# Bias products in four 32-row groups, and the spatial product of a gMLP layer split around the next V product

## The edit

V and S biases become products of 32 rows. The rows that hold the bias are copied to partitions 32, 64 and 96 by six small DMAs, and four biases, one in each group of 32 rows and each for another bank, are issued ahead of the four products that they start. A batch therefore claims four banks and waits for all four before its first bias. The spatial product of one head over four blocks now fills one bank with one bias of 512 columns; its eight heads are cut in two halves, and behind each half stands one half of the V product of the next tile. VectorE's order follows it (`spatial` in halves with half of `v_norm` behind each, `norm("f1", g - 1)` after them), and ScalarE scales V ahead of the squares of the residual and runs the next tile's V GELUs right behind the U GELUs. The sample's spatial product uses 64 rows in its bias too.

```diff
@@ -730,24 +730,30 @@
                 norm_stat(after, order[-1])
             over(thirds, ("dm", l, LAST, order[-1], 7))
 
-        def v_product(g, t):
+        def v_product(g, t, parts=(0, 4)):
             nb = 64 if t == 4 else 128
-            pe.wait_ge(*n.at("ht", "sg", t, 7))
             blocks = range(1 if t == 4 else 4)
-            for ii, hf in ([(ii, hf) for hf in range(2) for ii in blocks] if t == 0 else
-                           [(ii, hf) for ii in blocks for hf in range(2)]):
-                iv = BLOCK_AT[("v", g, hf)]
-                if ii == 0:
-                    pe.wait_ge(*n.at(*block_ready(iv)))
-                b, before = banks.take(("vm", t, ii, hf))
-                pe.wait_ge(*n.at("free", *before))
-                if t == 0 and ii == 0 and hf == 0:
-                    pe.wait_ge(*n.at("br"))
-                wv = view_kn(iv)
-                for k in range(8):
-                    pe.matmul(PS[b][:nb, :], ht(t, k, None, ii * 128, nb), wv[:, k, :], start=(k == 0), stop=False)
-                pe.matmul(PS[b][:nb, :], ONES2[:, :nb], BR[:, 1, hf * 512:(hf + 1) * 512], start=False,
-                          stop=True).then_inc(*n.tick("vm", t, ii, hf))
+            order = [(ii, hf) for hf in range(2) for ii in blocks] if t == 0 else [(ii, hf) for ii in blocks for hf in range(2)]
+            if t == 0:
+                pe.wait_ge(*n.at("rows4"))
+            for first in parts[:1 if t == 4 else 2]:
+                batch = order[first:first + 4]
+                places = [banks.take(("vm", t, ii, hf)) for ii, hf in batch]
+                for b, before in places:
+                    pe.wait_ge(*n.at("free", *before))
+                for r, ((ii, hf), (b, _)) in enumerate(zip(batch, places)):
+                    pe.matmul(PS[b][:nb, :], ONES2[32 * r:32 * r + 32, :nb], BR[32 * r:32 * r + 32, 1, hf * 512:(hf + 1) * 512],
+                              start=True, stop=False)
+                if first == 0:
+                    pe.wait_ge(*n.at("ht", "sg", t, 7))
+                for (ii, hf), (b, _) in zip(batch, places):
+                    iv = BLOCK_AT[("v", g, hf)]
+                    if ii == 0:
+                        pe.wait_ge(*n.at(*block_ready(iv)))
+                    wv = view_kn(iv)
+                    for k in range(8):
+                        ins = pe.matmul(PS[b][:nb, :], ht(t, k, None, ii * 128, nb), wv[:, k, :], start=False, stop=(k == 7))
+                    ins.then_inc(*n.tick("vm", t, ii, hf))
 
         def u_product(g, group, half):
             iu = BLOCK_AT[("u", g, half)]
@@ -758,25 +764,37 @@
                     product(("umm", t, c), [(wu[:, k, (c % 4) * 128:(c % 4) * 128 + 128], ht(t, k)) for k in range(8)], TILES[t][1])
             n.mark(("done", iu), ("umm", group[-1], 4 * half + 3))
 
-        def s_product(t):
-            nb = 64 if t == 4 else 128
-            if t == 0:
-                pe.wait_ge(*n.at("bl"))
-            for i in range(1 if t == 4 else 4):
-                vb = VB[4] if t == 4 else VB[i]
-                pe.wait_ge(*n.at("vb", t, i))
-                for hh in range(2):
-                    b, before = banks.take(("sm", t, i, hh))
-                    pe.wait_ge(*n.at("free", *before))
-                    for hj in range(4):
-                        h = hh * 4 + hj
-                        o = PS[b][:, hj * 128:hj * 128 + nb]
-                        pe.matmul(o, vb[:nb, h * 128:(h + 1) * 128], BDB[:, h, :] if t == 4 else WM[:, h, :], start=True, stop=False)
-                        if t == 4:
-                            ins = pe.matmul(o, ONES2[:, :], BRS[:, h, :], start=False, stop=True)
-                        else:
-                            ins = pe.matmul(o, BL[:, h * 128:(h + 1) * 128], BR[:, 0, h * 128:(h + 1) * 128], start=False, stop=True)
-                    ins.then_inc(*n.tick("sm", t, i, hh))
+        def s_product(t, hh):
+            if hh == 0:
+                for i in range(4):
+                    pe.wait_ge(*n.at("vb", t, i))
+            heads = range(4 * hh, 4 * hh + 4)
+            places = [banks.take(("sm", t, h)) for h in heads]
+            for b, before in places:
+                pe.wait_ge(*n.at("free", *before))
+            for r, (h, (b, _)) in enumerate(zip(heads, places)):
+                pe.matmul(PS[b][:, :].rearrange("p (i n) -> p i n", i=4), BL[32 * r:32 * r + 32, h * 128:(h + 1) * 128],
+                          BR[32 * r:32 * r + 32, 0, h * 128:(h + 1) * 128].unsqueeze(1).broadcast_to([32, 4, 128]),
+                          start=True, stop=False)
+            for h, (b, _) in zip(heads, places):
+                for i in range(4):
+                    ins = pe.matmul(PS[b][:, i * 128:i * 128 + 128], VB[i][:, h * 128:(h + 1) * 128], WM[:, h, :],
+                                    start=False, stop=(i == 3))
+                ins.then_inc(*n.tick("sm", t, h))
+            if hh == 1:
+                n.mark(("sm", t, 3, 1), ("sm", t, 7))
+
+        def s_sample():
+            pe.wait_ge(*n.at("vb", 4, 0))
+            for hh in range(2):
+                b, before = banks.take(("sm", 4, 0, hh))
+                pe.wait_ge(*n.at("free", *before))
+                for hj in range(4):
+                    h = hh * 4 + hj
+                    o = PS[b][:, hj * 128:hj * 128 + 64]
+                    pe.matmul(o, VB[4][:64, h * 128:(h + 1) * 128], BDB[:, h, :], start=True, stop=False)
+                    ins = pe.matmul(o, ONES2[:64, :], BRS[:64, h, :], start=False, stop=True)
+                ins.then_inc(*n.tick("sm", 4, 0, hh))
 
         def o_product(g, group, half, between=None):
             io = BLOCK_AT[("o", g, half)]
@@ -876,26 +894,30 @@
         norm_stat("sg", 3)
         u_product(0, [0], 0)
         u_product(0, [0], 1)
-        s_product(0)
-        for g in (1, 2):
-            v_product(g, g)
-            for hf in range(2):
-                n.mark(("done", BLOCK_AT[("v", g, hf)]), ("vm", g, 3, 1))
-            o_product(g - 1, [g - 1], 0)
-            o_product(g - 1, [g - 1], 1)
-            u_product(g, [g], 0)
-            u_product(g, [g], 1)
-            s_product(g)
-            norm_stat("f1", g - 1)
-        v_product(3, 3)
+        for g in range(3):
+            if g > 0:
+                o_product(g - 1, [g - 1], 0)
+                o_product(g - 1, [g - 1], 1)
+                u_product(g, [g], 0)
+                u_product(g, [g], 1)
+            s_product(g, 0)
+            v_product(g + 1, g + 1, (0,))
+            s_product(g, 1)
+            if g > 0:
+                norm_stat("f1", g - 1)
+            v_product(g + 1, g + 1, (4,))
+            if g < 2:
+                for hf in range(2):
+                    n.mark(("done", BLOCK_AT[("v", g + 1, hf)]), ("vm", g + 1, 3, 1))
         v_product(3, 4)
         for hf in range(2):
             n.mark(("done", BLOCK_AT[("v", 3, hf)]), ("vm", 4, 0, 1))
         o_product(2, [2], 0)
         u_product(3, [3, 4], 0)
         u_product(3, [3, 4], 1)
-        s_product(3)
-        s_product(4)
+        s_product(3, 0)
+        s_product(3, 1)
+        s_sample()
         o_product(2, [2], 1)
         o_product(3, [3, 4], 0)
         norm_stat("f1", 2)
@@ -1176,18 +1198,17 @@
                     gate(0, s, j, t)
         last_slice(0, "sg")
 
+        v_gelu(0)
+        root("sg", 3)
         for g in range(3):
-            v_gelu(g)
+            v_scale(g)
             if g > 0:
                 squares("f1", g - 1)
-            else:
-                root("sg", 3)
-            v_scale(g)
             u_gelu([g], 0)
             u_gelu([g], 1)
+            v_gelu(g + 1)
             if g > 0:
                 root("f1", g - 1)
-        v_gelu(3)
         v_scale(3)
         v_gelu(4)
         u_gelu([3, 4], 0)
@@ -1396,9 +1417,9 @@
                               op=ALU.add).then_inc(*n.tick("xd", l, s, t, m))
             n.mark(("free", "dm", l, s, t, m), ("xd", l, s, t, m))
 
-        def v_norm(t):
+        def v_norm(t, blocks=range(4)):
             nb = 64 if t == 4 else 128
-            for ii in range(1 if t == 4 else 4):
+            for ii in [0] if t == 4 else blocks:
                 i = 4 if t == 4 else ii
                 v = V[ii]
                 for hf in range(2):
@@ -1417,20 +1438,28 @@
                 dve.scalar_tensor_tensor(out=V[0][:nb, :], in0=V[0][:nb, :], scalar=SDV[:nb, 4, :], in1=BCB[:nb, :],
                                          op0=ALU.mult, op1=ALU.add).then_inc(*n.tick("vn"))
 
-        def spatial(t):
-            nb = 64 if t == 4 else 128
-            for i in range(1 if t == 4 else 4):
-                for hh in range(2):
-                    dve.wait_ge(*n.at("sm", t, i, hh))
-                    if i == 0 and hh == 0:
-                        dve.wait_ge(*n.at("ug", t, 7))
-                        dve.wait_ge(*n.at("umm", t, 7))
-                    dve.tensor_tensor(
-                        out=ht(t, hh * 4, hh * 4 + 4, i * 128, nb),
```

(56 more changed lines are left out.)

## What the kernel has to compute

```python
def _sgu_mixer(h, w_in, b_in, ln_g, ln_b, w_s, b_s, w_out, b_out):
    z = jax.nn.gelu(h @ w_in + b_in, approximate=False)          # (B, L, 2*D_SGU)
    u, v = z[..., :D_SGU], z[..., D_SGU:]
    v = _layernorm(v, ln_g, ln_b)
    ...
    mask = jnp.tril(jnp.ones((c, c), dtype=w_s.dtype))
    w = w_s[:, :c, :c] * mask                                    # (H, c, c) causal position mixing
    mixed = jnp.einsum('hts,bnshd->bnthd', w, vc) + jnp.transpose(b_s[:, :c])[:, :, None]
    out = (u * mixed.reshape(B, L, D_SGU)) @ w_out + b_out
    return out, v

# in the step
x = x + _sgu_mixer(_rmsnorm(x, sgu_norm_g), ...)
x = x + _swiglu(_rmsnorm(x, ffn_norm_g), w_gate, w_up, w_down)
```

## Where the time went without the edit

| what | value |
|---|---|
| median of 3 runs | 1467.33 us (1466.59 to 1467.99) |
| profiled execution | 1469.34 us; span of its slowest core 1468.3 us |
| TensorE busy | 1402.5 us, 96% of the span |
| VectorE, ScalarE busy | 730.9 us (50%), 452.9 us (31%) |
| gMLP stage, 770 to 962 us | TensorE busy 190.40 us of 192.00, granted clock 1.00 |
| spatial products and their biases (L774 and L778) | 128 and 128, 219 ns each, 15.2 us busy each |
| biases of V (L749) | 32 of 128x512 and 2 for the sample, 379 ns each, 12.1 us busy for the 32 |
| V products (L748), tiles 0 to 3 | 250 recorded, 379 ns each |
| chain that ended last | TensorE 89%, VectorE 4%, ScalarE 2% |

### Profiler output for the unedited kernel

How to read it: one execution, slowest core, us unless ns; L and a number is a source line. 1 busy time by engine, 2 the same in 40 slices (tenths; PEclk the granted TensorE clock), 3 DMA queues, 4 the chain that set the end, 5 groups by cost and what they waited for, 6 DMA issues and landing times.

```text
span 1468.3 us, 23278 instructions; the slowest of 8 cores (1462.6 to 1468.3 us)
## 1 busy us (share of the span) xinstructions
PE 1402.5 (96%) x8376; PEld 697.9 (48%) x8504; DVE 730.9 (50%) x1169; ACT 452.9 (31%) x679; POOL 49.0 (3%) x105
## 2 busy tenths in 40 slices
PE   5899968999999999999999999999999999999996
PEld 2366543444444444445444455544444444444554
DVE  3654367755627464134477665543614313425358
ACT  4644364541010101100447256532010111010254
POOL 0110000000000000000000000000000000000000
PEclk9999978999999999999999999999999999999998
DMA  9585799132404030122027678750313004111005
GB/s 221 122 181 156 198 235 193 31 58 31 92 13 75 14 58 15 31 57 42 17 44 132 103 127 142 135 103 0 59 29 58 15 12 75 22 38 29 1 29 209
DMA packets 58844, 117.53 MB, mean 80 GB/s; under 512 B 4479, under 2 KB 42879, under 8 KB 51022
## 3 DMA queue, kind: packets, MB, share of 16 engines
q0 software_dynamic: 12672, 67.77, 27.1%
q1 hardware_dynamic: 46062, 48.27, 11.1%
HBM read 161.05 MB, written 24.44 MB: 126 GB/s over the span
## 4 chain that ended last, share of the span: by engine, by line
PE 89%; DVE 4%; issue 3%; ACT 2%; DMA 2%; SPq 0%; DVEq 0%; ACTq 0%
PE ps L437 69%; PE ps L514 6%; PE ps L748 4%; PE ps L549 2%; PE ps L629 1%; PE ps L465 1%; PE ps L485 1%; DMA GA<-gsc 1%; DVE HT L1218 1%; DVE CH L1333 1%; PE ps L449 1%; DMA XT<-xt 1%; DVE XT L1371 1%; DVE YF L1725 1%; PE ps L774 1%
## 5 line engine op out<-in xcount | busy, mean ns | idle before, releaser
L437 PE MATMUL ps<-HT,RB 128*128 128x512 bf16 (+1 forms) x3313 | 721.0, 375 | 4.2
L437 PEld LDWEIGHTS ps<-HT,RB 128*128 128x128 bf16 x3392 | 328.7, 98 | 377.4 <-issue 0.7
L437 PE MATMUL ps<-HID,RB 128*128 128x512 bf16 (+1 forms) x1413 | 304.2, 374 | 1.7 <-DVE HID L1384 0.3
L1395 DVE TENSOR_TENSOR XT<-ps,XT 128x512 f32<-128x512 f32 (+1 forms) x328 | 218.7, 678 | 77.1 <-PE ps L437 76.4
L437 PEld LDWEIGHTS ps<-HID,RB 128*128 128x128 bf16 x1440 | 140.4, 98 | 161.7 <-issue 0.6
L1384 DVE TENSOR_TENSOR HID<-ps,SGB 128x512 bf16<-128x512 f32 (+2 forms) x114 | 64.7, 581 | 227.6 <-PE ps L437 210.0
L1384 DVE TENSOR_TENSOR HID<-ps,SG 128x512 bf16<-128x512 f32 (+1 forms) x110 | 64.0, 595 | 204.2 <-PE ps L437 172.8
L1020 ACT ACTIVATE SGB<-ps 128x512 f32<-128x512 f32 (+2 forms) x114 | 57.6, 509 | 341.0 <-PE ps L437 340.1
L1020 ACT ACTIVATE SG<-ps 128x512 f32<-128x512 f32 (+1 forms) x110 | 57.1, 521 | 336.6 <-PE ps L437 335.2
L925 ACT ACTIVATE HT<-XT 128x1024 bf16<-128x1024 f32 (+2 forms) x64 | 80.1, 1266 | 101.3 <-PE ps L437 41.4
L1218 DVE SCALAR_TENSOR_TENSOR HT<-XT,VEC,RSTD 128x512 bf16<-128x512 f32 x112 | 75.8, 746 | 44.0 <-ACT RSTD L937 44.0
(11 more groups left out here) (172 smaller groups left out, 913.2 us busy)
## 6 DMA issues: line engine op xcount, KB each, us to landing
RB<-w_in POOLq DMA_DIRECT2D x16, 1024.0 KB, 13.3
RB<-w_gate POOLq DMA_DIRECT2D x10, 1024.0 KB, 12.6
RB<-w_up POOLq DMA_DIRECT2D x10, 1024.0 KB, 13.3
RB<-w_down POOLq DMA_DIRECT2D x10, 1024.0 KB, 10.2
RB<-w_out POOLq DMA_DIRECT2D x8, 1024.0 KB, 15.2
csc<-STG SPq DMA_DIRECT2D x12, 544.0 KB, 7.3
y_p<-YF SPq DMA_DIRECT2D x6, 1024.0 KB, 4.0
CH<-csc SPq DMA_DIRECT2D x8, 576.0 KB, 7.2
```

Of the source, the lines that this page charges most:

```text
L437: ins = pe.matmul(PS[b][:, :cols], w, x, start=(i == 0), stop=(i == len(pairs) - 1))
L1395: dve.tensor_tensor(out=xtile(t, m), in0=PS[banks.of[("dm", l, s, t, m)]][:, :w], in1=xtile(t, m), op=ALU.add).then_inc(*n.tick("xd", l, s ...
```

## Measured

New time over old: 1.0112, so slower.

With 22 runs of each kernel the ratio of the changed kernel to the kernel before is 1.0112 (95% interval 1.0082 to 1.0143), the medians are 1491.65 and 1489.80 us, the lowest times 1468.92 and 1466.59 us. These numbers can't be read without one fact: in most runs of either kernel (20 of 22 changed, 15 of 22 before, counted by times over 1475 us) at least one neighbouring pair of cores has a longer span and a lower mean granted clock, most often some 24 us and 0.97, and in a few runs 100 us and more.

What follows compares the result with a forecast made beforehand. TensorE was taken to bound the stage, busy 190.40 of 192.00 us. Savings of 3.6 + 3.0 + 1.2, less 4.6 for waits, plus 0.5 for small old waits, gave 3.5 us; with 0.8 us discounted, 1464.6 us (1461.0 to 1468.5).

Steps and rivals of the forecast that it cites:

- The wait: Second V batch of tiles 2 and 3 waits for spatial head 4's bank: about 2.3 us, twice, 4.6 us lost.
- Four biases side by side: V bias batches: lower bound plus two row-layout changes, 0.4 us a batch, 3.1 us for eight; 3.9 us saved.
- The way to a slower kernel: Row groups run one after another: some ten exposed batches cost 0.65 us more each, 1471 us; slower by over 0.2%: 0.10.
- Tile 0 and V(1): 0.5 us in tile 0's first half partly lost to U GELUs gating V(1); tile 0's spatial product saves about nothing.
- The middle: V(2), V(3), spatial products of tiles 1 and 2: cheaper V biases, and 1.0 us saved per tile's spatial product.
- The tail: Spatial product of tile 3, 1.0 us saved, and the sample's equal 64-row products, some 1.2 us.
- The sample's 64-row products: Sample's spatial product: equal row counts save 16 × 0.08, some 1.2 us.
- a discount: On the summed saving of 3.5 us: 0.8 us taken off for things only half hidden.

## Afterwards

### Why the prediction missed the time, and what it had right

The prediction expected a small gain, 1464.6 us within 1461.0 to 1468.5 us. The changed kernel takes 1469.8 us where no core is slowed in the convolution stage, against 1468.3 us before. The main cause: the change saves 6.0 us of TensorE's time in the gMLP stage, and two waits that its bank rotation brings, with the drops of the clock behind them, take 4.6 to 7.8 us back. With the `f1` statistic (the norm statistic that takes a bank between the halves of the spatial product and of V) moved behind the second V batch and all else kept, the gMLP stage takes 187.5 us on all cores; as changed it takes 192.1, 193.8 or 195.3 us; before it took 193.5 us. The two waits for spatial head 4 (2.18 and 2.32 us) cost 4.5 us, and each may be followed by a stretch at half clock, which costs 1.4 to 1.7 us more (195.3 less 193.8, 193.8 less 192.1). The median of 1491.65 us and the ratio of 1.0112 are not the work of these products. The kernel before has a median of 1489.80 us over as many runs, where the prediction set out from 1467.33 us. What lies behind the stage takes 502.5 to 502.9 us in both kernels, and on the slowed cores that were traced in the changed kernel the some 24 us by which they are longer lie ahead of it, at a granted clock of 0.81 where the others had 1.00. The kernel before has cores as long, with as low a mean clock, in most of its runs. A repeat gave 1.0059 with 1.0 inside its interval. Why some pairs of cores are slowed no run shows.

Point by point:

- The wait was foreseen: about 2.3 us, twice, since the statistic's bank shifts the rotation onto the bank of spatial head 4 and VectorE normalises two blocks of V before it multiplies that head. It was 2.18 and 2.32 us, and the trace shows VectorE doing just that.
- The step that failed is the price of that wait. The prediction counted 4.6 us of idle time and nothing for the clock: the granted clock of 1.00 that the stage had before was carried over without a word. The kernel before had no wait over 0.5 us in the stage and no drop. In the changed kernel 13 of 16 profiled cores had one or two (18 in all): the 32 V products behind the wait take 8.77 us instead of 7.08 us. That is 0 to 3.2 us a core, 1.8 us in the mean (18/16 × 1.6), which turns 1.4 us of gain into 0.5 us of loss in the mean stage (193.95 after 193.49 us).
- What follows from that was missed too: the metric is the slowest of eight cores, and a core with both drops has a stage 1.8 us longer than before (195.3 after 193.5 us). That this is what makes the slowest core 1.5 us longer fits but is not shown by itself: in the repeat the slowest core had both drops, and of all eight it also came to the stage last (771.16 us).
- Four biases side by side were put at 0.4 us a batch, with no row to show it; they take 0.33 us, and 0.96 us when they share one row group. The Trainium skill, "TensorE: Matmul & The Clock Gate", section "Measured speedup vs the span model", gives 3.07 times for four row tiles of 32 rows and 512 columns. The trace here gives 2.9 times (0.96 / 0.33, switch included). The way to a slower kernel that the prediction named, 1471 us if the row groups ran one after another, did not come about.
- Tile 0 and V(1) were to give nearly 2 us, four batches at 0.5 us, partly lost. From the start of the stage to the output product of tile 0 TensorE took 51.16 us after 51.64 us: 0.5 us. The U GELUs hold up the spatial product of tile 0 by 0.56 us and V(1) by 0.91 us, and taking away the 1.5 us wait at the very start, with the four biases of that batch issued one by one, moved nothing: the stage kept its length.
- The middle, V(2), V(3) and the spatial products of tiles 1 and 2, was sized well. It was to give some 4 us beside the two waits and gave 3.9 us: from the output product of tile 0 to that of tile 2, 98.79 us before, 99.42 us after with 4.50 us of waiting in it.
- The tail, with the spatial product of tile 3 and the sample, was put at 2.2 us and gave 1.55 us (from the output product of tile 2 to the end of the stage, 41.51 after 43.06 us). The sample's 64-row products gave more than priced, 1.5 us (0.79 after 2.26 us); tile 3 gave less, with waits of 0.53 and 0.17 us for U GELUs ahead of its two halves.
- Without drops, then, the stage is 1.4 us shorter where the prediction had 3.5 us by its sum and 2.7 us after a discount. Its terms as written add up to 3.7 us, a slip of 0.2 us that decides nothing.

### What to carry to other kernels

When an order of products is changed under a rotating set of buffers, count who owned each bank that a batch claims; one small product in between can turn a finished reader into one that hasn't begun. Price a new wait of two microseconds on TensorE with what the clock may do behind it, and for a metric of the slowest core look at the unlucky core too. If whole runs scatter by 20 us, compare one stage core by core: here it repeated within 0.1 us and showed a gain of 6.0 us that the ratio of run times (0.9992) hid.

### What the runs showed of the hardware that was not expected

- The cause of a drop of the clock is not settled by the length of a wait. The same wait of 2.18 us, in the same kernel and execution, was followed by full clock on one core and by a drop on another: 32 products in 7.08 or 8.77 us. In the two profiled executions of the changed kernel 18 of 32 such waits were followed by a drop, while its waits of up to 1.5 us in the same stage were not. With all biases in one row group the wait of 1.5 us was followed by a drop on four of eight cores: 31 recorded products behind it took 8.77 us on core 0, 32 took 7.08 us on core 1. On two of the eight another drop began 2.8 us behind a wait of 0.53 us.
- A bias product of 32 rows and 512 columns that stands alone among products of 128 rows holds TensorE as long as four of them side by side in four row groups: 0.32 us (770.55 to 770.87 us on core 1, with the biases of the first batch issued one by one) and 0.33 us (862.72 to 863.05 us). A bias of 128 rows took a slot of 0.22 us.
- Products of unlike row counts in turn (64 and 128 rows, 64 columns) started every 0.13 us in the sample's spatial product; with 64 rows in both they start every 0.03 us (945.02, 945.05, 945.08 us on core 0).
- A batch of four row groups, as this kernel issues it, waits for four free banks at once. The Trainium skill, "TensorEngine Tiling (Array Packing)", "Gotcha 1: PSUM Pressure", says that row tiling raises the pressure on PSUM, as different row tiles write to different banks. The trace agrees: all four new kinds of wait in the changed kernel are waits of a bias batch for its banks.
